# Routing of eight retrieval heads: three groups (2, 3, 3) recut into four groups of two, with new places in the schedule

**Trace summary.** How to read it: one execution, slowest core, us unless ns; L and a number is a source line. 1 busy time by engine, 2 the same in 40 slices (tenths; PEclk the granted TensorE clock), 3 DMA queues, 4 the chain that set the end, 5 groups by cost and what they waited for, 6 DMA issues and landing times.

```text
span 2991.6 us, 31408 instructions
## 1 busy us (share of the span) xinstructions
PE 2631.0 (88%) x8784; PEld 1375.1 (46%) x8784; DVE 2215.9 (74%) x5940; ACT 1253.8 (42%) x3799; POOL 1294.9 (43%) x1069
## 2 busy tenths in 40 slices
PE   7689998899988998788898889989898899988787
PEld 6445453554544534444354544455443554532232
DVE  6488967878778876678767886788867878666664
ACT  3145444353444544344344443435434354443333
POOL 0134355334453344334344345533345333456565
PEclk9799999999999999999999999999999999999999
DMA  5499999999999999999999999999999999999998
GB/s 212 162 421 408 407 418 417 414 401 402 421 417 419 402 407 416 420 383 403 414 414 418 418 413 401 415 420 402 413 413 421 417 384 378 422 421 421 421 395 369
DMA packets 167696, 1192.27 MB, mean 399 GB/s; under 512 B 20312, under 2 KB 20320, under 8 KB 24672
## 3 DMA queue, kind: packets, MB, share of 16 engines
q0 software_dynamic: 147456, 1073.81, 87.4%
q1 hardware_dynamic: 20064, 116.45, 9.6%
HBM read 1188.09 MB, written 2.10 MB: 398 GB/s over the span
## 4 chain that ended last, share of the span: by engine, by line
PE 38%; DMA 24%; DVE 18%; issue 9%; POOL 8%; ACT 3%; POOLq 0%; DVEq 0%; ACTq 0%; SPq 0%
PE acc L1079 25%; DMA ring<-uv,eidx 24%; POOL ring L586 8%; PE ps L849 6%; DVE ring L1578 6%; PE ps L841 2%; PE ps L1033 2%; DVE mix L1406 1%; ACT diag L804 1%; DVE routing L1487 1%; DVE routing L1480 1%; ACT acts L798 1%; PE ps L931 1%; DVE routing L1494 1%; PE ps L1066 1%
## 5 line engine op out<-in xcount | busy, mean ns | idle before, releaser
L1079 PE MATMUL acc<-ring,diag 128*128 128x512 f32 x4096 | 1936.4, 621 | 285.4 <-ACT diag L804 284.2
L586 POOL DMA_INDIRECT ring<-uv,eidx x1024 | 1287.5, 1257 | 1674.3 <-PE acc L1079 1247.6
L1578 DVE CUSTOM_DVE_ANT_0 ring<-xn,ring 128x1024 f32<-128x1024 f32 x1024 | 1223.5, 1224 | 601.5 <-DMA ring<-uv,eidx 589.0
L1079 PEld LDWEIGHTS acc<-ring,diag 128*128 128x128 f32 x4096 | 776.2, 197 | 1349.1 <-issue 813.1
L796 ACT ACTIVATE gel<-dots 128x1 f32<-128x1 f32 x1024 | 206.4, 202 | 1167.4 <-DVE dots L1578 1164.8
L804 ACT ACTIVATE diag<-ident,acts 128x128 f32<-128x128 f32 x1024 | 411.0, 401 | 63.8 <-PE acc L1079 31.0
L798 ACT ACTIVATE acts<-gel,gates 128x1 f32<-128x1 f32 x1024 | 301.7, 295 | 33.4
L841 PE MATMUL ps<-wr,xT 128*128 128x256 f32 (+3 forms) x864 | 153.2, 330 | 3.0 <-DMA wr<-w_all 3.0
L1406 DVE SCALAR_TENSOR_TENSOR mix<-glu,pcol,mix 128x128 f32<-128x128 f32 x480 | 147.6, 349 | 7.4
L841 PEld LDWEIGHTS ps<-wr,xT 128*128 128x128 f32 x864 | 137.8, 192 | 32.8 <-issue 18.2
L849 PEld LDWEIGHTS ps<-xT,kept 128*128 128x128 f32 x1088 | 127.1, 194 | 10.2 <-issue 7.2
(11 more groups left out here) (277 smaller groups left out, 1580.9 us busy)
## 6 DMA issues: line engine op xcount, KB each, us to landing
wr<-w_all SPq DMA_DIRECT2D x60, 1024.0 KB, 9.3
kept<-w_all SPq DMA_DIRECT2D x22, 1024.0 KB, 10.4
ring<-uv,eidx POOLq DMA_INDIRECT x1024, 12.4
wr<-w_all SPq DMA_DIRECT2D x8, 1056.0 KB, 9.7
wr<-w_all SPq DMA_DIRECT2D x12, 512.0 KB, 8.1
wr<-w_all SPq DMA_DIRECT2D x6, 640.0 KB, 8.7
pmat<-mats SPq DMA_DIRECT2D x2, 1408.0 KB
kept<-w_all SPq DMA_DIRECT2D x4, 512.0 KB, 21.5
```

What stands on the lines that cost most here:

```text
L586: nc.gpsimd.indirect_dma_start(out=ring[:, s * 2 * D:(s + 1) * 2 * D], out_offset=None, in_=uv[:, :], in_offset=bass.IndirectOffsetOnAxis( ...
L1079: last = T.matmul(acc[:, n * 512:(n + 1) * 512], diag[:, d * P:(d + 1) * P], ring[:, a:a + 512], start=False, stop=False, skip_group_check ...
L1578: V_.tensor_tensor_reduce(out=u_row, in0=xn(u)[:, :], in1=u_row, scale=1.0, scalar=0.0, op0=ALU.mult, op1=ALU.add, accum_out=dots[:, s:s + ...
```

**Timings so far.**

| what | before |
|---|---|
| median of 3 runs | 2997.34 us (2996.23 to 3001.75) |
| profiled execution | 2993.3 us |
| its span | 2991.6 us |
| granted TensorE clock, mean | 0.961 |
| busy: PE / DVE / ACT / POOL | 2631.0 / 2215.9 / 1253.8 / 1294.9 us |
| gathers (L586) | x1024, 12.4 us to landing |
| queue of the gathers | 1073.81 MB, 87.4% of 16 engines' span |
| all DMA | 1192.27 MB, mean 399 GB/s |
| dot product of a slot on DVE (L1578) | x1024, mean 1224 ns |
| chain that ended last | PE 38%, DMA 24%, DVE 18%, issue 9%, POOL 8%, ACT 3% |

**Computes.**

```python
def peer_ffn(x, w_pq, sub_keys, u_emb, v_emb):
    # 8 product-key retrieval heads over 128^2 single-neuron experts, top-16 each
    q = (xt @ w_pq).reshape(t, PEER_HEADS, 2, PEER_HALF)
    sc = jnp.einsum('thpd,hpnd->thpn', q, sub_keys)
    s1, i1 = lax.top_k(sc[:, :, 0], PEER_TOPK)
    s2, i2 = lax.top_k(sc[:, :, 1], PEER_TOPK)
    cand = (s1[..., :, None] + s2[..., None, :]).reshape(t, PEER_HEADS, 256)
    top_s, top_i = lax.top_k(cand, PEER_TOPK)
    e1 = jnp.take_along_axis(i1, top_i // PEER_TOPK, axis=-1)
    e2 = jnp.take_along_axis(i2, top_i % PEER_TOPK, axis=-1)
    experts = (e1 * PEER_KEYS + e2).reshape(t, PEER_HEADS * PEER_TOPK)   # 128 a token
    gates = jax.nn.softmax(top_s, axis=-1)
    a = jnp.einsum('tkd,td->tk', u_emb[experts], xt)
    return jnp.einsum('tk,tkd->td', jax.nn.gelu(a) * gates, v_emb[experts])

for l in range(2):
    x = x + mix(rmsnorm(x)) @ w_out[l]
    x = x + peer_ffn(rmsnorm(x), ...)
```

**Change tried.** The eight heads are cut into groups 0 to 3 of two heads each. Groups 0 and 1 are routed in the last gaps of their own unit (25 to 27 and 28 to 31), groups 2 and 3 in the next unit's gaps 0 to 5 and 15 to 20. For the first unit, whose stages run ahead of all slots, group 1 is left out there and done in gaps 0 to 3 of the next, beside group 2. Group 3 has the buffer of its own, which group 2 had. Some convolution pieces and the attention product (`pe.PV`, `pe.bqk`) move by a gap. Group 1's counter of links gets a semaphore of its own.

```diff
--- before.py
+++ after.py
@@ -39,8 +39,9 @@
 PH = 8
 KEYS = 128
 TOPK = 16
-ROUTED = ((0, 2), (2, 5), (5, PH))
-OWN = 2
+ROUTED = ((0, 2), (2, 4), (4, 6), (6, PH))
+OWN = 3
+LATE_FROM = 2
 SLOTS = PH * TOPK
 EXPERTS = KEYS * KEYS
 EPS = 1e-6
@@ -122,6 +123,7 @@
 RING = 8
 LAPS = SLOTS // (2 * RING)
 LATE_LINKS = 46
+MID_LINKS = 23
 DVE_LINKS = 165
 ACT_LINKS = 1
 
@@ -132,41 +134,46 @@
 
 
 SCHEDULE = [
-    "act.norm1 dve.r1a",
-    "act.norm1T dve.xn1 dve.r1b pe.norm1",
-    "act.rope dve.setup dve.r1c pe.D0 pe.D1",
-    "act.D act.gates1 dve.r1d pe.A0",
-    "dve.glu dve.r1e pe.A1",
-    "act.A dve.conv0 dve.r1f",
-    "act.lat act.Q dve.lat dve.conv1 dve.conv2 pe.Q pe.lat",
+    "act.norm1 dve.r2a",
+    "act.norm1T dve.xn1 dve.r2b pe.norm1",
+    "act.rope dve.setup dve.r2c pe.D0 pe.D1",
+    "act.D act.gates2 dve.r2d pe.A0",
+    "dve.glu dve.r2e pe.A1",
+    "act.A dve.conv0 dve.r2f",
+    "act.lat act.Q dve.lat dve.conv1 pe.Q pe.lat",
     "act.bconv dve.bconv dve.qk pe.B0",
-    "dve.mask dve.conv3 pe.B1 pe.qkT",
-    "act.B act.qkT act.bgate dve.bgate dve.conv4 dve.bin pe.S",
-    "act.exp dve.max dve.conv5 pe.C0 pe.PV pe.bqk",
-    "act.PT dve.r2a",
+    "dve.mask dve.conv2 pe.B1 pe.qkT",
+    "act.B act.qkT act.bgate dve.bgate dve.conv3 dve.bin pe.S",
+    "act.exp dve.max dve.conv4 pe.C0",
+    "act.PT dve.conv5 pe.PV pe.bqk",
     "act.bqk act.rows dve.oA dve.rows dve.conv6 pe.C1 pe.mixT0",
     "act.C act.mixT0 dve.conv7 dve.vn0 pe.cols pe.ydT",
     "act.decay dve.decay dve.swish0 dve.vn pe.scores pe.sg",
-    "dve.swish1 dve.sg dve.weigh pe.num",
-    "act.swish act.mixT2  dve.hidden dve.r2b pe.mixT1 pe.mixT2",
-    "dve.swish2 dve.r2c pe.gain2 pe.out0",
-    "act.gates2 dve.gateb dve.r2d pe.out1 pe.mixT3 pe.out2",
-    "act.mixT3 dve.r2e dve.r2f",
-    "pe.out3",
+    "dve.swish1 dve.sg dve.weigh dve.r3a pe.num",
+    "act.swish act.mixT2  dve.hidden pe.mixT1 pe.mixT2",
+    "dve.swish2 dve.gateb dve.r3b pe.gain2 pe.out0",
+    "act.gates3 dve.r3c dve.r3d pe.out1 pe.mixT3 pe.out2",
+    "act.mixT3 dve.r3e",
+    "dve.r3f pe.out3",
     "act.norm2 dve.norm2",
     "act.norm2T dve.xn2 pe.norm2",
     "pe.q0",
     "act.q0 act.sc0 pe.sc0 pe.q1",
-    "act.q1 dve.r0a dve.r0b pe.q2",
-    "act.q2 act.sc1 dve.r0c pe.sc1 pe.q3",
-    "act.q3 act.sc2 dve.r0d pe.sc2",
-    "act.gates0 dve.r0e dve.r0f",
-    "",
-    "",
-    "",
+    "act.q1 dve.r0a dve.r0b pe.sc1 pe.q2",
+    "act.sc1 act.q2 act.gates0 dve.r0c dve.r0d pe.sc2 pe.q3",
+    "act.sc2 act.q3 dve.r0e dve.r0f pe.sc3",
+    "act.sc3 dve.r1a",
+    "dve.r1b dve.r1c",
+    "act.gates1 dve.r1d",
+    "dve.r1e dve.r1f",
 ]
 
-LATE = {"dve.r1a", "dve.r1b", "dve.r1c", "dve.r1d", "act.gates1", "act.gates2", "dve.r2a", "dve.r2b", "dve.r2c", "dve.r2d", "dve.r2e", "dve.r2f", "dve.r1e", "dve.r1f"}
+FIRST = []
+DEFERRED_GAPS = [
+    "dve.r1a dve.r1b", "dve.r1c", "dve.r1d act.gates1", "dve.r1e dve.r1f",
+]
+DEFERRED = {name for gap in DEFERRED_GAPS for name in gap.split()}
+LATE = {"act.gates2", "act.gates3", *(f"dve.r{g}{c}" for g in (2, 3) for c in "abcdef")}
 
 assert len(SCHEDULE) == SLOTS // GROUP
 
@@ -365,6 +372,7 @@
         chunk_done = sem("chunk_done")
         dve_link = sem("dve_link")
         late_link = sem("late_link")
+        mid_link = sem("mid_link")
         act_link = sem("act_link")
         pool_link = sem("pool_link")
         ms_ready = {n: sem(f"ms_{n}") for n in ("norm1", "latents", "norm2")}
@@ -451,13 +459,17 @@
 
 
             mine = [[(pieces[name], name in LATE) for name in gap.split() if name in pieces] for gap in SCHEDULE]
-            for gap in mine:
-                for piece, late in gap:
-                    if not late:
-                        piece(0)
+            first = [name for gap in FIRST or SCHEDULE for name in gap.split() if name in pieces]
+            for name in first:
+                if name not in LATE and name not in DEFERRED:
+                    pieces[name](0)
             handoff(0)
             for u in range(1, UNITS):
                 for group, gap in enumerate(mine):
+                    if u == 1 and group < len(DEFERRED_GAPS):
+                        for name in DEFERRED_GAPS[group].split():
+                            if name in pieces:
+                                pieces[name](0)
                     for piece, late in gap:
                         piece(u)
                     if group == 0 and u > 1:
@@ -813,7 +825,7 @@
                 "act.swish": swish,
                 **{f"act.mixT{n}": (lambda u, n=n: evac_mixT(u, n)) for n in (0, 2, 3)}, "act.norm2": norm2, "act.q0": lambda u: queries_out(u, 0, 2), "act.q1": lambda u: queries_out(u, 2, 4),
                 "act.q2": lambda u: queries_out(u, 4, 6), "act.q3": lambda u: queries_out(u, 6, 8), "act.sc0": lambda u: key_scores_out(u, 0), "act.sc1": lambda u: key_scores_out(u, 1),
-                "act.gates0": lambda u: gate_exps(u, 0), "act.gates1": lambda u: gate_exps(u - 1, 1), "act.gates2": lambda u: gate_exps(u - 1, 2), "act.sc2": lambda u: key_scores_out(u, 2),
+                "act.gates0": lambda u: gate_exps(u, 0), **{f"act.gates{g}": (lambda u, g=g: gate_exps(u - 1 if g >= LATE_FROM else u, g)) for g in range(1, len(ROUTED))}, "act.sc2": lambda u: key_scores_out(u, 2), "act.sc3": lambda u: key_scores_out(u, 3),
                 "act.norm1T": evac_xT1,
                 "act.norm2T": evac_xT,
             }, turn, lambda u: None, lambda u: None)
@@ -1055,7 +1067,7 @@
                 channels_by(u, AFTER_OUT + n, n // 2, n % 2 * 256).then_inc(chunk_done, 1)
 
             def key_scores(u, g):
-                pe.wait_ge(qpT_ready, nth(u, 4, (1, 3, 4)[g]))
+                pe.wait_ge(qpT_ready, nth(u, 4, g + 1))
                 if g > 0:
                     pe.wait_ge(scs_ready, nth(u, len(ROUTED), g))
 
@@ -1453,12 +1465,18 @@
             KEY_LISTS = (KEYS, 2)
             SUM_LISTS = (TOPK * TOPK, 1)
 
-            late_links = [0]
+            late_links, mid_links = [0], [0]
 
             def rlink(u, g, ins, held=False):
 
                 if g == 0:
                     link(u, ins, held)
+                elif g < LATE_FROM:
+                    mid_links[0] += 1
+                    ins.then_inc(mid_link, 1)
+                    dve.wait_ge(mid_link, nth(u, MID_LINKS, mid_links[0]))
+                    if held:
+                        hold()
                 else:
                     late_links[0] += 1
                     ins.then_inc(late_link, 1)
@@ -1495,8 +1513,10 @@
                 rlink(u, g, last, held=True)
 
             def route_a(u, g):
-                if g == 1:
+                if g == LATE_FROM:
                     late_links[0] = 0
+                elif g == 1:
+                    mid_links[0] = 0
                 dve.wait_ge(scs_ready, nth(u, len(ROUTED), g + 1))
                 hold()
                 top8(u, g, *KEY_LISTS, s_top, 0)
@@ -1596,7 +1616,7 @@
                 "dve.rows": mlstm_rows, "dve.decay": mlstm_decay, "dve.weigh": mlstm_weigh,
                 "dve.hidden": mlstm_hidden, "dve.swish0": conv_stats, "dve.sg": spatial_out,
                 "dve.swish1": conv_norm, "dve.gateb": gate_hidden, "dve.swish2": swish, "dve.norm2": norm2,
-                **{f"dve.r{g}{c}": (lambda u, g=g, f=f: f(u - 1 if g else u, g)) for g in range(len(ROUTED))
+                **{f"dve.r{g}{c}": (lambda u, g=g, f=f: f(u - 1 if g >= LATE_FROM else u, g)) for g in range(len(ROUTED))
                    for c, f in zip("abcdef", (route_a, route_b, route_c, route_d, route_e, route_f))},
             }, turn, close, handoff)
 
```

**Effect.** The kernel needs nearly the same time, 0.46% less.

The changed kernel takes 2985.16 us (median of 15 runs, 2981.04 to 2998.22), the kernel before 2999.68 us beside it (15 runs, 2995.17 to 3007.59). The ratio is 0.9954, with a 95% interval of 0.9943 to 0.9964: 0.46% faster, about 14 us.

A forecast was written before the change was run, and what follows sets the result against it. The prediction took the DMA queue of the expert-row gathers (1,024, 2.5 us each at 421 GB/s) as the bound from the first routed tokens on. Its sum was 2997 - 27 - 3 + 5 = 2972 us, range 2950 to 2990 (8 in 10).

The forecast's parts named there:

- all three of its terms: Whole kernel: 27 us won near gap 19, 3 us won by the attention product's move, 5 us lost at unit ends.
- the load on VectorE at the end of a unit: Gaps 25 to 31: two groups' routing, 35 us, just fits 36 us of slack; 5 us lost in all.
- The 3 us: Attention product one gap later: TensorE need not hold back a turn's four slots for ScalarE's copy; 3 us won.
- The late indices: Near gap 19: slot 80's gather waits for the third group's indices; about 3.4 us a unit, 27 us over eight, won.
- The strongest way to the other side: Gaps 25 to 31: VectorE falls behind, 5 us lost a round, 35 in seven units; about 3002 us; slower 0.06.

**Why the prediction was right or wrong.**

Faster was forecast, and 2972 us in a range of 2950 to 2990. The kernel took 2985.16 us, 14 us under the kernel before beside it where 25 were forecast. The side and the range held; the size did not, and the sum was wrong in all three of its terms. The one furthest off is the load on VectorE at the end of a unit, put at 5 us and seen as 34. That the time still fell into the range is in part luck: a cost put 29 us too low and a gain put 11 us too high stand against 14 us more from the attention product and 15 us that were not in the sum.

"Lost time" here is, for a gap (the turn of four slots, 32 to a unit), its time times (421 minus its GB/s) over 421, summed over the eight units of one profiled execution.

**What made the kernel faster.** The main cause is that TensorE's attention product, with the mLSTM products beside it, moved from gap 10 to gap 11, which the prediction put at 3 us. With this move alone the kernel before takes 2987.01 us, ratio 0.9954 (0.9938 to 0.9971); the whole change has 0.9954 (0.9943 to 0.9964); and with the product put back the changed kernel takes 2999.38 us, ratio 1.0008 (0.9989 to 1.0026). Gap 11 lost 17.4 us, and 0.0 after. The prediction said that TensorE held back gap 10's four slots for ScalarE's copy of the probabilities. It did hold them back, but at its own work: of the 62.3 us from gap 9's last to gap 10's first accumulating matmul (seven units), it was idle for the copy in 2.4. A projection, the transposes and both products stood in gap 10, 7.7 to 10.1 us a unit, and nothing in gap 11; after, 3.3 us stand ahead of the slots in gap 10 and 3.0 to 6.7 in gap 11. The 3 us were guessed, with no row of gap 11 behind them.

**The late indices.** The prediction took 27 us for gathers that wait for the third group's indices near gap 19. The wait was real: in all eight units that gather began 1.1 us after the write of its indices began, and with the last two pieces of the last group's search put into gap 23, where gap 22 would be early enough, the changed kernel took 3004.99 us, 14 us more by the ratios, with 26 us lost in gaps 22 to 24. The size of that wait's price stays open, since the same pieces in gap 22, with the indices written 7 us ahead of the gather, cost more still (3026.55 us). Gaps 18 and 19 lost 21.1 us in the kernel before and still lose 5.5, so 15.6 were won and not 27, and no run shows how much of that is the earlier indices and how much the search of two heads there in place of three. The 27 came from three stretches, 3.4 us a unit, two of them in the last two units, where the loss is largest (11 of the 21.1 us) and where 5.4 us stay with the indices long ready: stretches of 366 and 270 GB/s have become 367 and 355. How long GpSimd was idle also says little of the price. TensorE and GpSimd in the second unit of the kernel before:

```profile
718.42 3.60 PE L1033 MATMUL ps<-wr,xT 128*128 128x512 f32 x8
721.86 7.03 PE L1079 MATMUL acc<-ring,diag 128*128 128x512 f32 x16
...
727.19 1.73 POOL L586 DMA_INDIRECT ring<-uv,eidx  x1 [10.12 <-PE acc L1079]
```

In the changed kernel a gather follows 2.7 us after the start of such a group of 16 matmuls (986.92 and 989.61 in its third unit). That gives 724.6 us here, and the gather came at 727.19: an estimate of 2.6 us late, although GpSimd had been idle for 10.12. In the changed kernel it still sits idle for 6.7 to 9.8 us ahead of the gather of slot 80, with the indices there. Nor is the lateness the price: it is 1.6 to 2.9 us in seven units and 6.7 in the last, and those units lost between 0.0 (the fourth) and 6.3 us (the seventh).

**The load on VectorE at the end of a unit.** The prediction counted 35 us of routing into 36 us of slack in gaps 25 to 31, said that it just fits, and took 5 us as lost. This is the step that failed by most. Lost time grew by 12.6 us in gaps 25 to 31 and by 21.6 us in gaps 0 to 3 of the next unit, a place that the prediction did not look at. With the search of the second group left out (its slots get the first group's indices), everything else in place, the kernel takes 2966.8 us, 17 us less, and gaps 0 to 3 lose 3.0 us in place of 25.9. The loss shows mostly a few gaps behind the load: VectorE was busy for 35.45 of 44 us in the sixth unit's gaps 28 to 31, which still ran at 413 GB/s, and the rate fell to 353 GB/s in gaps 2 and 3 of the seventh, where TensorE was busy for 21 of 21 us. How the one leads to the other (places of the ring that come free late) is read from the traces; that VectorE's work for the group is the cause of the loss in gaps 0 to 3 is shown. The loss in gaps 25 to 31 went only from 18.4 to 15.0 us with it, and its cause stays open. ScalarE's wait for the scores, the rival, is not the cause: with its exponentials a gap later the kernel takes 2989.2 us, ratio 0.9970, no less.

**What the prediction left out.** The recut also brought gains in places that the sum did not have: gaps 7 to 9 and 16 and 17 lose 15.3 us less. They stay with the attention product put back, so they belong to the recut with its new places (two heads in place of three in gaps 0 to 5 and 15 to 20, some convolution pieces a gap or two later). That VectorE's lighter load is the reason was not tested by itself, but the reverse was: three heads' routing packed into gaps 13 to 17 of the kernel before made it 3035.08 us, 35 us slower, with VectorE busy 13.07 of 14 us.

**The strongest way to the other side** was that VectorE falls behind at each unit's end and 35 us are lost. The traces have 34 us of new loss there and behind it, so this happened almost in full. The kernel was not slower all the same, since the product's move brought 14 us and not 3, and those other gaps 15.

In the sum: 17.5 (gaps 10 and 11) + 15.6 (gaps 18 and 19) + 15.3 (gaps 7 to 9, 16 and 17) won, 34.2 given back (gaps 25 to 31 and 0 to 3), 2.3 in the rest: 11.9 us of the profiled pair, whose spans differ by 10.5.

**What to carry to other kernels.**

Where a queue is the bound and other work is interleaved with its consumers, make the table of its rate gap by gap, and not of a few bad stretches: each row of it is about the most that a change can win there, and the loss may appear some gaps behind its cause. Add up, for each gap, what an engine has to do ahead of its own turn: TensorE had 7.7 to 10.1 us in one gap and nothing in the next, and two names moved in the schedule were worth 14 us, as much as the whole change. Slack counted to its end (35 of 36 us) did not hold here: 17 us came back when one group's search was left out. And the same 5.5 us of VectorE's work cost 36 us more in gap 22, and 14 us more in gap 23, than in gaps 19 and 20.

**What the runs showed of the hardware.**

- A DMA share of 1.01 was seen at 404, at 413 and at 421 GB/s, so near 1 the share does not tell whether the queue is full. In deeper losses it falls too (0.91 at 367 GB/s, 0.71 at 274). Over the 40 slices of the kernel before it is not 98% or 99% throughout: from the third slice on it lies at 0.93 or above, and at 0.89 in the last.
- A wait's named releaser misleads: in seven of the eight units of the kernel before, the gather of slot 80 is put down to TensorE, though each began 1.1 us after the write of its indices began, and one is put down to VectorE.
- The fourth group costs ScalarE sixteen more loads of its function table, 133 in place of 117: eight at the line of the exponentials (31 in place of 23) and eight at that of the gelu, in this line of the page of the changed kernel (52 of them before):

```profile
L808 ACT ACT_TABLE_LOAD x60 | 77.0, 1283 | 11.8 <-DVE dots L1598 10.8
```

The Trainium skill's page "ScalarE: Activation LUTs", in "What ACT_TABLE_LOAD costs", gives about 1283 ns for one load; the trace agrees, with 1283 ns. ScalarE is busy for 43% of the span, and moving its exponentials by a gap made the kernel no faster; whether the sixteen loads cost time was not tested.
